# Gating the stick-breaking output: from ScalarE and GpSimd to one VectorE instruction

**Profiler page.** One profiled execution on the slowest core, in us unless ns is written; L12 is line 12 of the kernel. 1 busy time (PEld: TensorE's weight loads), 2 busy tenths in 40 slices (PEclk: granted clock), 3 DMA queues, 4 the chain that ended last, 5 costly groups with the idle time before them and its releaser, 6 DMA issues.

```text
span 4623.1 us, 79719 instructions
## 1 busy us (share of the span) xinstructions
PE 4301.9 (93%) x29678; PEld 2452.3 (53%) x29678; DVE 3453.8 (75%) x5563; ACT 1764.6 (38%) x2634; POOL 1129.5 (24%) x1489
## 2 busy tenths in 40 slices
PE   8987999999899998889999879999998999988899
PEld 6433545754466676454464335457544666765543
DVE  2685999999799764554537859999997997645445
ACT  3553211211177786330035522122112777864300
POOL 4220035500155342110033100354001553411100
PEclk9998999999999999999999989999999999999999
DMA  2102210211232003885211022102112320048832
GB/s 81 31 15 63 66 24 29 78 53 52 77 107 84 27 29 115 278 282 167 93 48 31 17 64 62 24 31 79 52 52 78 113 74 27 29 130 292 278 113 91
DMA packets 343764, 396.99 MB, mean 86 GB/s; under 512 B 100311, under 2 KB 264242, under 8 KB 340050
## 3 DMA queue, kind: packets, MB, share of 16 engines
q1 hardware_dynamic: 318034, 375.10, 25.8%
q10 hardware_dynamic: 25344, 16.79, 1.3%
HBM read 297.71 MB, written 94.14 MB: 85 GB/s over the span
## 4 chain that ended last, share of the span: by engine, by line
PE 76%; issue 7%; DVE 5%; ACT 5%; DMA 2%; SPq 2%; POOL 2%; ACTq 1%; POOLq 0%; DVEq 0%
PE banks L884 20%; PE banks L887 13%; PE banks L2142 10%; PE banks L328 5%; PE banks L368 4%; PE banks L1545 3%; DVE arena L1388 3%; PE banks L1515 3%; PE banks L1529 2%; PE banks L1212 2%; PE banks L1250 2%; PE banks L1839 1%; PE banks L1844 1%; PE banks L1234 1%; PE banks L1855 1%
## 5 line engine op out<-in xcount | busy, mean ns | idle before, releaser
L1037 DVE TENSOR_SCALAR_CACHE_REDUCE arena<-arena 128x1920 uint8<-128x1920 f32 (+13 forms) x896 | 1259.1, 1474 | 0.0
L884 PE MATMUL banks<-arena 128*128 128x512 f32 x2176 | 937.4, 592 | 0.0
L884 PEld LDWEIGHTS banks<-arena 128*128 128x128 f32 x2176 | 410.1, 189 | 520.3 <-issue 520.0
L887 PE MATMUL banks<-arena 128*128 128x384 f32 (+1 forms) x2048 | 620.0, 459 | 2.4 <-POOLq L142 2.4
L1388 DVE TENSOR_TENSOR_SCAN arena<-arena 128x129 f32<-128x129 f32 (+3 forms) x480 | 551.4, 1222 | 32.8 <-ACT arena L1274 21.5
L467 DVE SCALAR_TENSOR_TENSOR arena<-arena 128x512 f32<-128x512 f32 (+3 forms) x532 | 403.3, 758 | 121.7 <-ACT arena L433 72.0
L887 PEld LDWEIGHTS banks<-arena 128*128 128x128 f32 x2048 | 380.3, 189 | 207.2 <-POOLq L142 2.6
L2142 PE MATMUL banks<-arena 128*128 128x512 f32 x1024 | 444.7, 597 | 14.4 <-DMA arena<-in_w_out 14.4
L1610 DVE CUSTOM_DVE_ANT_0 arena<-banks,arena 128x512 f32<-128x512 f32 (+3 forms) x480 | 269.4, 607 | 169.6 <-PE banks L1515 169.5
L433 ACT ACTIVATE arena<-banks 128x1024 f32<-128x1024 f32 (+3 forms) x304 | 278.2, 919 | 245.8 <-PE banks L368 134.9
L368 PE MATMUL banks<-arena 64*128 64x512 f32 (+3 forms) x1216 | 308.9, 594 | 60.9 <-ACT arena L433 59.6
(11 more groups left out here) (202 smaller groups left out, 5527.6 us busy)
## 6 DMA issues: line engine op xcount, KB each, us to landing
arena<-in_cache_sb_kv SPq DMA_DIRECT2D x256, 384.0 KB, 4.3
arena<-in_cache_dsa_kv SPq DMA_DIRECT2D x144, 128.0 KB, 4.2
arena<-in_x_prompt SPq DMA_DIRECT2D x32, 512.0 KB, 4.2
arena<-mixT SPq DMA_DIRECT2D x32, 512.0 KB, 4.0
arena<-xs SPq DMA_DIRECT2D x32, 512.0 KB, 4.4
arena<-in_cache_dsa_kv ACTq DMA_DIRECT2D x112, 128.0 KB, 4.5
arena<-in_w_in SPq DMA_DIRECT2D x8, 1536.0 KB, 7.4
out<-arena SPq DMA_DIRECT2D x64, 192.0 KB, 1.9
```

The source lines that it names most:

```text
L884: m = nc.tensor.matmul(bank[i % 4][:, :], W2[c % 2][:, k, j * P:(j + 1) * P], xT[:, k, t * FREE:(t + 1) * FREE], start=(k == 0), stop=(k = ...
L887: m = nc.tensor.matmul(bank[i % 4][:, 0:WD[name]], xT[:, k, t * P:(t + 1) * P], W2[c % 2][:, k, 0:WD[name]], start=(k == 0), stop=(k == KC ...
L1037: nc.vector.tensor_scalar(dummy[j % 2][:, 0:v.shape[-1]], v, thr[:, t:t + 1], 0.0, ALU.is_ge, ALU.add, accum_out=history[:, k, t:t + 1]).t ...
```

**Old kernel.**

| what | value |
|---|---|
| time, median of 3 runs | 4624.81 us (4621.03 to 4625.05) |
| profiled execution: its time, its span | 4624.81 us, 4623.1 us |
| TensorE matmul busy | 4301.9 us (93%) |
| VectorE busy | 3453.8 us (75%) |
| ScalarE busy | 1764.6 us (38%) |
| GpSimd busy | 1129.5 us (24%) |
| mean granted TensorE clock | 0.976 of full speed |

**Computes.**

```python
def stick_breaking(q, k, v, q_pos, k_pos):
    z = jnp.einsum('bqhd,bkhd->bhqk', q, k).astype(jnp.float32) * HEAD_DIM ** -0.5
    causal = (k_pos[None, :] < q_pos[:, None])[None, None]
    log_beta = jax.nn.log_sigmoid(z)
    log_keep = jnp.where(causal, jax.nn.log_sigmoid(-z), 0.0)
    after = lax.cumsum(log_keep, axis=3, reverse=True) - log_keep
    a = jnp.where(causal, jnp.exp(log_beta + after), 0.0)
    return jnp.einsum('bhqk,bkhd->bqhd', a.astype(v.dtype), v)

def trunk_layer(x, pos, past, conv_buf, w_in, conv_w, w_out, ln_g, ln_b):
    h = jnp.einsum('btd,de->bte', x, w_in)
    (cb, cc, ch, cg, sq, sk, sv, sg, dq, dk, dv, dg, iq, ik, iw) = split_in(h)
    ...                                       # A: y_a = cb * conv3(cc * ch) * silu(cg)
    y_b = over_query_blocks(lambda qb, pb: stick_breaking(qb, k_sb, v_sb, pb, k_pos), (q_sb,), pos)
    y_b = y_b.reshape(bn, t, D_SB) * jax.nn.silu(sg)
    ...                                       # C: top-256 sparse attention, softmax, times silu(dg)
    out = jnp.einsum('bte,ed->btd', jnp.concatenate([y_a, y_b, y_c], axis=-1), w_out)
    return layer_norm(DN_ALPHA * x + out, ln_g, ln_b), ...
```

**Patch.** The end of a tile in the stick-breaking stage was two steps: ScalarE added the bias and copied PSUM to a small SBUF buffer, and GpSimd multiplied that by the gate. Now one VectorE instruction reads PSUM, adds the bias and multiplies by the gate, four units behind the scans; the small buffer and its semaphore go, and TensorE's reuse of the two PSUM banks waits for that instruction. Beside this, three scalings on GpSimd lose a second multiplication by 1.0, the bias arithmetic on GpSimd becomes (v - 1) * c in place of -c * v + c, and the last copies of the convolution state count on a semaphore of their own.

```diff
--- before.py
+++ after.py
@@ -149,7 +149,7 @@
             meet(eng, n)
 
 
-        s_one, s_init = raw_sem("consts_set"), raw_sem("dram_rows_copied")
+        s_one, s_init = raw_sem("consts_set"), raw_sem("start_copied")
 
         def start_sync(sp):
             load_x_tile(sp, 0, 0)
@@ -990,11 +990,11 @@
                     if t < 3:
                         nc.gpsimd.tensor_copy(nxt[:, 0:2], u[:, FREE:FREE + 2]).then_inc(s_pp, 1)
                         n += 1
-                    nc.gpsimd.tensor_scalar(hc, u[:, 2:FREE + 2], cwT[:, b, 2:3], 1.0, ALU.mult, ALU.mult).then_inc(s_pp, 1)
+                    nc.gpsimd.tensor_scalar(hc, u[:, 2:FREE + 2], cwT[:, b, 2:3], None, ALU.mult).then_inc(s_pp, 1)
                     n += 1
                     for k in (1, 0):
                         pool.wait_ge(s_pp, at(s_pp, n))
-                        nc.gpsimd.tensor_scalar(rC_flat[:, 0:FREE], u[:, k:FREE + k], cwT[:, b, k:k + 1], 1.0, ALU.mult, ALU.mult).then_inc(s_pp, 1)
+                        nc.gpsimd.tensor_scalar(rC_flat[:, 0:FREE], u[:, k:FREE + k], cwT[:, b, k:k + 1], None, ALU.mult).then_inc(s_pp, 1)
                         n += 1
                         pool.wait_ge(s_pp, at(s_pp, n))
                         nc.gpsimd.tensor_tensor(hc, hc, rC_flat[:, 0:FREE], ALU.add).then_inc(s_pp, 1)
@@ -1091,7 +1091,6 @@
         stayT = [carve(1024) for _ in range(3)]
         bV, bdV = ([sets[u][k].rearrange("p (t c) -> p t c", t=NT) for u in range(2)] for k in range(2))
         bSG, bQT, bKT = ([sets[u][k] for u in range(2)] for k in range(2, 5))
-        byt = [carve(P) for _ in range(2)]
         keep, stay = ([carve(2 * 513).rearrange("p (h k) -> p h k", h=2) for _ in range(k)] for k in (3, 4))
         NPAIR = HSB // 2
         SUNITS = [(p, t, c) for p in range(NPAIR) for t in range(NT) for c in range(t // 4, -1, -1)]
@@ -1105,7 +1104,7 @@
         s_bz, s_bk, s_bm = sem("stick_z_in_psum"), sem("keep_ready", 2), sem("keep_masked")
         s_bs1, s_bd = sem("stick_scanned", 6), sem("value_steps_ready")
         s_bt, s_bc, s_bv = sem("productsT_in_psum", 3), sem("productsT_in_sbuf", 1), sem("products_applied", 2)
-        s_by, s_byt = sem("stick_y_gated", 2), sem("stick_y_in_sbuf", 2)
+        s_by = sem("stick_y_gated", 2)
         GL = 4
 
         def by_query(tile, w):
@@ -1241,7 +1240,7 @@
                 pe.wait_ge(s_bc, at(s_bc, L0 + m + 1))
                 if diagonal(m):
                     pe.wait_ge(s_bd, at(s_bd, 10 * l + (6 if t < 4 else 7, 8, 10)[p]))
-                    pe.wait_ge(s_byt, at(s_byt, l * 48 + g - 1))
+                    pe.wait_ge(s_by, at(s_by, l * 48 + g - 1))
                 for b in range(w // P):
                     kt = 4 * c + b
                     for h in range(2):
@@ -1287,24 +1286,13 @@
                 act.wait_ge(s_bv, at(s_bv, L0 + m - 2))
                 nc.scalar.copy(by_query(stayT[m % 3], w), halves_in_psum(w)).then_inc(s_bc, 1)
 
-            def finished(m):
-                p, t, c = SUNITS[m]
-                g = 16 * p + t
-                act.wait_ge(s_bv, at(s_bv, L0 + m + 1))
-                act.wait_ge(s_by, at(s_by, l * 48 + g - 1))
-                nc.scalar.activation(byt[g % 2], bank[6 + g % 2][:, 0:P], ACT.Identity, bias=bVlT[p % 2][:, t:t + 1]).then_inc(s_byt, 1)
-
-            for j in range(NSU // 2 + 3):
+            for j in range(NSU // 2 + 2):
                 for n in (2 * j - 1, 2 * j):
                     if 0 <= n < NSU:
                         keeps(n)
-                if 0 <= 2 * j - 3 < NSU:
-                    copies(2 * j - 3)
-                for m in (2 * j - 5, 2 * j - 4):
-                    if 0 <= m < NSU and SUNITS[m][2] == 0:
-                        finished(m)
-                if 0 <= 2 * j - 2 < NSU:
-                    copies(2 * j - 2)
+                for m in (2 * j - 3, 2 * j - 2):
+                    if 0 <= m < NSU:
+                        copies(m)
 
         BPIECES = [(SC_OFF[t] + a, min(SC_OFF[t] + a + FREE, SC_OFF[t + 1])) for t in SELTILES[0:NSEL - 1] for a in range(0, (t + 1) * P, FREE)]
         BAFTER = [n for n in range(NSU) if n >= 24 and diagonal(n) and SUNITS[n][1] >= 4][0:len(BPIECES) * 2]
@@ -1329,20 +1317,7 @@
                 pool.wait_ge(s_bd, at(s_bd, 10 * l + (9 if p == 2 else 5)))
                 nc.gpsimd.tensor_tensor(bdV[u][:, t0:t1, :], bdV[u][:, t0:t1, :], bV[u][:, t0:t1, :], ALU.subtract).then_inc(s_bd, 1)
 
-            def gated(m):
-                p, t, c = SUNITS[m]
-                g = 16 * p + t
-                pool.wait_ge(s_byt, at(s_byt, l * 48 + g + 1))
-                pool.wait_ge(s_bgl[p % 2], at(s_bgl[p % 2], pair_loaded(l, p, 1)))
-                pool.wait_ge(s_bys[g // 4 % 2], at(s_bys[g // 4 % 2], 16 * (l * 6 + g // 8)))
-                nc.gpsimd.tensor_tensor(byo[g // 4 % 2][:, t % 4 * P:(t % 4 + 1) * P], byt[g % 2], bSG[p % 2][:, t * P:(t + 1) * P],
-                                        ALU.mult).then_inc(s_by, 1)
-
-            for n in range(NSU + GL + 1):
-                if n >= NSU:
-                    if SUNITS[n - GL - 1][2] == 0:
-                        gated(n - GL - 1)
-                    continue
+            for n in range(NSU):
                 if n % SPAIR == SPAIR - 2 and n // SPAIR + 1 < NPAIR:
                     differences(n // SPAIR + 1, 0, NT)
                 if diagonal(n):
@@ -1353,10 +1328,8 @@
                     for k in range(2 if n in BAFTER else 0):
                         if done < len(BPIECES):
                             v = sc[:, BPIECES[done][0]:BPIECES[done][1]]
-                            nc.gpsimd.tensor_scalar(v, v, -OUT_OF_REACH, OUT_OF_REACH, ALU.mult, ALU.add)
+                            nc.gpsimd.tensor_scalar(v, v, 1.0, -OUT_OF_REACH, ALU.subtract, ALU.mult)
                             done += 1
-                if n > GL and SUNITS[n - GL - 1][2] == 0:
-                    gated(n - GL - 1)
                 if n == 1:
                     differences(0, 0, 4)
                 if n == 4:
@@ -1371,21 +1344,32 @@
             L0 = l * NSU
             bias_end(NT)
             dve.wait_ge(s_bd, at(s_bd, 10 * l + 3))
-            for n in range(NSU):
-                p, t, c = SUNITS[n]
-                a = FREE - chunk_width(n)
-                dve.wait_ge(s_bk, at(s_bk, L0 + n + 1))
-                if diagonal(n):
-                    dve.wait_ge(s_bm, at(s_bm, l * DIAGS[NSU] + DIAGS[n + 1]))
-                dve.wait_ge(s_bt, at(s_bt, L0 + n - 3))
-                for h in range(2):
-                    first = 1.0
-                    if not diagonal(n):
-                        b = FREE - chunk_width(n - 1)
-                        dve.wait_ge(s_bs1, at(s_bs1, 2 * (L0 + n - 1) + h + 1))
-                        first = stay[(n - 1) % 4][:, h, b:b + 1]
-                    k = keep[n % 3][:, h, a:FREE + 1][:, ::-1]
-                    nc.vector.tensor_tensor_scan(stay[n % 4][:, h, a:FREE + 1][:, ::-1], k, k, first, ALU.mult, ALU.min).then_inc(s_bs1, 1)
+            for n in range(NSU + GL):
+                if n < NSU:
+                    p, t, c = SUNITS[n]
+                    a = FREE - chunk_width(n)
+                    dve.wait_ge(s_bk, at(s_bk, L0 + n + 1))
+                    if diagonal(n):
+                        dve.wait_ge(s_bm, at(s_bm, l * DIAGS[NSU] + DIAGS[n + 1]))
+                    dve.wait_ge(s_bt, at(s_bt, L0 + n - 3))
+                    for h in range(2):
+                        first = 1.0
+                        if not diagonal(n):
+                            b = FREE - chunk_width(n - 1)
+                            dve.wait_ge(s_bs1, at(s_bs1, 2 * (L0 + n - 1) + h + 1))
+                            first = stay[(n - 1) % 4][:, h, b:b + 1]
+                        k = keep[n % 3][:, h, a:FREE + 1][:, ::-1]
+                        nc.vector.tensor_tensor_scan(stay[n % 4][:, h, a:FREE + 1][:, ::-1], k, k, first, ALU.mult, ALU.min).then_inc(s_bs1, 1)
+                if n >= GL and SUNITS[n - GL][2] == 0:
+                    m = n - GL
+                    p, t, c = SUNITS[m]
+                    g = 16 * p + t
+                    dve.wait_ge(s_bv, at(s_bv, L0 + m + 1))
+                    dve.wait_ge(s_bgl[p % 2], at(s_bgl[p % 2], pair_loaded(l, p, 1)))
+                    dve.wait_ge(s_blc, at(s_blc, 3 * l + p + 1))
+                    dve.wait_ge(s_bys[g // 4 % 2], at(s_bys[g // 4 % 2], 16 * (l * 6 + g // 8)))
+                    nc.vector.scalar_tensor_tensor(byo[g // 4 % 2][:, t % 4 * P:(t % 4 + 1) * P], bank[6 + g % 2][:, 0:P], bVlT[p % 2][:, t:t + 1],
+                                                   bSG[p % 2][:, t * P:(t + 1) * P], ALU.add, ALU.mult).then_inc(s_by, 1)
 
 
 
@@ -1590,7 +1574,7 @@
                 w = (DJOBS[e][0] + 1) * P
                 pool.wait_ge(s_dr, at(s_dr, J0 + e + 1))
                 for g in range(2):
```

(7 more changed lines are left out.)

**After the run.** New time over old: 1.0102, so slower.

The changed kernel takes 4672.17 us (median; 4669.49 to 4675.64) against 4624.93 us for the kernel before on the same chip. The ratio is 1.0102, with a 95% interval of 1.0085 to 1.0119: slower by 47 us. The span of its profiled execution is 4664.9 us, 41.8 us longer than before.

The account below looks back on a forecast made before the run. It took the stick-breaking stage to be bound by VectorE (273.68 of 289 us busy), then TensorE (259.05). Net VectorE -15, earlier masks -8 and TensorE waits +5 gave -18 us: 4607 us, range 4588 to 4634 us.

Parts of the forecast that it names:

- the GpSimd scalings without their second multiplication, and the reordered bias arithmetic, move nothing: On GpSimd: single-operation scalings and reordered bias arithmetic were claimed to move nothing; no time was allotted to them.
- the cost: Stick-breaking stage, VectorE: 96 added gate instructions at 290 ns each, 28 us more on the tightest engine.
- the gain: Stick-breaking stage, VectorE: scans freed of GpSimd gates, 0.45 us for each of 96, 43 us given back.
- 0.7 of such an operation's length delays VectorE: Scans beside GpSimd: two-input GpSimd operations hold VectorE up by about 0.7 of their length, read from 128x2048 tiles.
- Masks that start earlier, 8 us of gain: Stick-breaking stage, GpSimd queue: without gates ahead, masks start earlier, worth some 8 us over both layers.
- later PSUM banks, 5 us of loss: Stick-breaking stage, TensorE: values for a pair's first four tiles wait for a gate behind two later scans, some 5 us.
- The forecast for this part, 18 us: Gate move in the stick-breaking stage: VectorE work, scans, masks and TensorE's waits together make the kernel 18 us faster.
- its rival in the prediction, 28 us of loss to 4650 us: Stick-breaking stage: gates do not hold scans, VectorE gains 28 us, about 4650 us; slower by over 0.2% had chance 0.19.

**Why the prediction was wrong.**

The kernel was forecast to become 18 us faster and became 47 us slower.

**The step that failed is the sentence that the GpSimd scalings without their second multiplication, and the reordered bias arithmetic, move nothing.** The main cause of the loss is there. The softmax scaling on GpSimd in the sparse stage lost a multiplication by 1.0 and became three times slower for each element: 2.52 ns in place of 0.84 ns, 5119 ns in place of 1874 ns for 128x1920. The kernel before with that single argument changed took 4674.31 us, 1.0108 times the kernel before (interval 1.0091 to 1.0126), and the changed kernel with that single argument put back took 4625.01 us, a ratio of 0.9999 (0.9990 to 1.0008). The two runs, one from each side, leave nothing for any other cause. The prediction put this term at nothing without a reason. The kernel before holds no one-operation scaling on GpSimd to read a price from; the rows of that form are VectorE's, such as 1285 ns for 128x2048, and they do not carry over to GpSimd.

**How the longer scaling reached the end of the kernel.** TensorE transposes what GpSimd has scaled. Before, GpSimd was busy for 101 of the 294 us of the sparse stage in the first layer and idle before its scalings; after, for 258 of 316 us, and in the chain of waits a pair of scalings stood for 7.03 us. The gap that had hidden them was used up. A smaller part came through VectorE: its multiplication of 128x2 numbers by -1 was held until a GpSimd scaling had ended, 1008 ns in place of 174 ns, and ScalarE's exponentials waited for it (56.5 us in all). With that multiplication taken out, and the slow scaling left in, the kernel took 4657.10 us: at most some 15 of the 47 us went this way, and the rest through the length of the scaling, which then made up 76% of the chain of waits in this stage.

**That the other slow forms were harmless was right, but by luck.** The bias arithmetic as (v - 1) * c took 2522 ns in place of 1360 ns for 128x512, and the short-convolution scaling 1609 in place of 760 ns. With both slow and the sparse scaling quick, the kernel took 4625.01 us, as before. In the stick-breaking stage, where the bias arithmetic runs, GpSimd was then busy for 140 of 289 us, so it has room there. The prediction had not looked at how much room there was.

**The gate: the cost was right, the gain was too high.** The prediction priced the new VectorE instruction at 290 ns, 28 us in all; it measured 321 ns and 30.8 us. It took the scans to win 43 us, since GpSimd no longer ran a two-input multiplication beside them; they won 16.2 us (551.4 to 535.2 us), 0.17 us for a gate and not 0.45. The prediction had read, from a 128x2048 operation that holds a pair of scans for 3.9 us, that 0.7 of such an operation's length delays VectorE. This does not carry over to one of 128x128, since about half of its 935 ns was GpSimd waiting for VectorE and not the other way round: a gate with no scan beside it took 457 ns. In the trace of the kernel before, 93 of the 96 gates end 248 to 261 ns after a scan has ended, and the scan behind is only 0.16 to 0.22 us longer than one with no GpSimd instruction beside it.

**Masks that start earlier, 8 us of gain, and later PSUM banks, 5 us of loss: neither was seen.** The gates did leave GpSimd's part of the chain of waits in the stick-breaking stage, where one had stood for up to 1.37 us. But VectorE was as full as before (273.59 busy us of 289 against 273.68), and its waits for masks, 2.0 us over both layers, were 2.0 us afterwards too. No instruction in the trace waited for the new gate to free a PSUM bank. With the gate moved alone the kernel took 4620.08 us, 0.9993 times the time before (0.9984 to 1.0002), and the stage was 1 us shorter in each layer, which is less than it varies by between runs. The forecast for this part, 18 us, was too high by more than ten; its rival in the prediction, 28 us of loss to 4650 us, did not come about either, although the measured total lies beyond that figure for another reason.

**What to carry to other kernels.**

Count no arithmetic as free or saved on GpSimd before a row shows that form: dropping a multiplication by 1.0 there made a scaling three times slower, and writing (v - 1) * c for c * v - c made it slower too. When a diff changes several things, price the small ones by how often they run and whether they stand between two busy engines, not by how they look; the one argument in the sparse stage ran 180 times, on tiles of 128x128 to 128x1920, and made the whole result. Work moved from a crowded engine's neighbour onto that engine can come out even when it takes interference away, but what it gives back has to be read at the size of the operation that goes, and by whose wait its recorded length holds.

**What the runs showed of the hardware.**

- GpSimd's `tensor_scalar` in float32, slope between 128x128 and 128x1920: multiply by a pointer scalar and multiply by 1.0, 0.84 ns for an element; multiply and add 0.0, (1880 - 376) / 1792 = 0.84 ns; multiply alone, 2.52 ns; subtract 0.0 and multiply, 3.35 ns. So two quick pairs, and at three and four times their price a single multiplication and another pair. The Trainium skill, "GPSIMD Engine Reference", section "Engine selection", has GpSimd roughly at line rate with one input. The quick pairs come near to that: 1874 ns for 128x1920, where VectorE takes 1285 ns for 128x2048. The other two forms, 5119 and 6737 ns, do not, and here the measurement decides. Why the forms differ no run shows.
- A 128x2 multiplication on VectorE was held by up to 3.3 us beside GpSimd (3452 ns at most, where 174 ns is its mean without the long scalings), while the VectorE reduction just ahead of it stayed at 159 to 160 ns. Written as a negated result of that reduction, the same number cost no hold.
- On VectorE a held instruction makes those queued behind it look slow in the profile: a reciprocal of 495 ns and a PSUM gate of 501 ns went back to 167 and 290 ns once the held one was gone, with GpSimd as slow as ever.
- A GpSimd multiplication of two 128x128 inputs that runs beside VectorE scans (two inputs in SBUF as well) ends 248 to 261 ns after a scan ends, in 93 of 96 cases, and is recorded at up to 1487 ns for it; alone it takes 457 ns. The scan behind it is held for 0.16 to 0.22 us. A 128x2048 one, 5.3 us long, holds one scan up to 5477 ns in place of 1255.
